# Order of the combined projection, and the place of the long depthwise convolution, the latents' norm and the key's rotation

## The diff under test

The projection's order becomes gated pair, latents, key and dt, xbc, z, in the plan, in TensorE's program and in ScalarE's. All 248 taps of the long convolution run on VectorE inside the projection block, between and after the gated products, and between the pairs of the short convolution. The taps always go in pairs of channel tiles. The output rows overwrite input rows that are used up, and the first two are copied into place at the end. The latents' sums of squares, their norm and the key's rotation move into the projection block too. Attention, SSD and branches have no taps; the layer norm's two steps go to (0, 0, 2) and (0, 1, 0), and some buffers get other places.

```diff
-LN_AFTER = {(1, 1, 0): "mu", (1, 1, 2): "var"}
+LN_AFTER = {(0, 0, 2): "mu", (0, 1, 0): "var"}
...
+CONV_PAIRS = [(0, 1), (2, 3), (4, 5), (6, 7)]
+def conv_rows(K):
+    rows = K.at(A_UIN, KD, UIN)
+    return [rows[:, (k - 2) % KD, 0:UOUT] for k in range(KD)]
...
 def long_convolution(K, dve):
+    uin, first = K.at(A_UIN, KD, UIN), K.at(A_CONV, 2, UOUT)
+    rows = [first[:, 0, :], first[:, 1, :]] + conv_rows(K)[2:]
+    for ms in CONV_PAIRS:
+        K.wait_taken(dve, ("a", ms[1]))
+        if ms[0]:
+            dve.wait_ge(K.S["u_conv_done"], ms[0])
         yield from taps(K, dve, rows, uin, V_UW, V_UB, CW, UOUT, KD, "u_conv_done", ms)
+CONV_GATE, CONV_LATENT, CONV_SCALE, CONV_XBC = 17, 56, 14, 10
...
 def project_in(K, l):
...
         @block.scalar
         def _(act):
+            for m in range(KD):
+                if m >= 2:
+                    K.wait_taken(act, ("a", m - 2))
+                K.wait_full(act, ("gt", m))
+                K.took(nc.scalar.activation(sig[:, m % 2, :], K.bank(("gt", m))[:, 0:TOK], ACT.Sigmoid), ("gt", m))
...
             for t in range(T):
+                K.wait_taken(act, ("cqkv", t))
+                nc.scalar.activation(squares[:, t, 0:Q_RANK], cqkv[:, t, 0:Q_RANK], ACT.Square,
+                                     accum_out=st[:, 16 + t:17 + t])
...
+            act.wait_ge(S["lat_var"], 1)
+            nc.scalar.activation(st[:, 16:22], st[:, 16:22], ACT.Sqrt).then_inc(S["ln_std"], 1)
...
         @block.vector
         def _(dve):
+            conv = long_convolution(K, dve)
...
+            gated(0)
+            gated(1)
+            for m in range(2, KD):
+                convolve(CONV_GATE)
+                gated(m)
+            convolve(CONV_LATENT)
+            dve.wait_ge(S["sq_ready"], 3)
...
+            convolve(CONV_SCALE)
+            dve.wait_ge(S["ln_std"], 1)
+            dve.wait_ge(S["dve_step"], steps(nc.vector.reciprocal(st[:, 16:22], st[:, 16:22])))
+            for t in range(T):
+                nc.vector.tensor_scalar(cqkv[:, t, 0:Q_RANK], cqkv[:, t, 0:Q_RANK], st[:, 16 + t:17 + t], None,
+                                        ALU.mult).then_inc(S["cq_ready"], 1)
...
+            for t in (1, 2):
+                rope(K, dve, krdt[:, t:t + 1, 0:ROPE], krp[:, t:t + 1, NOPE:QK],
+                     turned[:, 32 * t:32 * t + 32].unsqueeze(1), 1, t, "kr_ready" if t == 2 else None)
             for m in range(0, XC, 2):
                 K.wait_taken(dve, ("xbc", m + 1))
                 for _ in taps(K, dve, xbc, xin, V_CW, None, XW, XOUT, 6, "x_conv_done", (m, m + 1)):
                     pass
-            for m in range(0, KD, 2):
-                for j in (m, m + 1):
...
+                convolve(CONV_XBC)
+            for _ in conv:
+                pass
+            dve.wait_ge(S["u_conv_done"], KD)
+            nc.vector.tensor_copy(uin[:, KD - 2:KD, 0:UOUT], K.at(A_CONV, 2, UOUT)).then_inc(S["u_conv_done"], 1)
...
 def attention(K, l):
...
                     K.took(nc.vector.tensor_copy(pT[h % 3][:, 0:512], b[:, :]), (step, h))
-                    for _ in range(CONV_HEAD):
-                        next(K.conv)
...
 def ssd(K, l):
...
-                    for _ in range(CONV_UNIT):
-                        next(K.conv)
...
 def branches(K, l):
...
-                for _ in range(per_block):
-                    next(conv, None)
                 if (br, h, m) in LN_AFTER:
```

More of the change, by code:

```diff
@@ L196, in plan @@
     G.add(("modT", 0), "dve")
+    for m in range(KD):
+        G.add(("gt", m), "act")
+        use(("big", W_GLU + 2 * (m // 4)), ("gt", m))
+        G.add(("a", m), "dve")
+        use(("big", W_GLU + 2 * (m // 4) + 1), ("a", m))
     for t in range(T):
@@ L202, in plan @@
         use(("small", 0), ("krdt", t))
+    for m in range(XC):
+        G.add(("xbc", m), "act")
+        use(("big", W_XBC + m // 4), ("xbc", m))
     for h in range(2):
@@ L206, in plan @@
             use(("big", W_Z + h), ("z", h, t))
[L207 to L214, removed]
     for n in LATE_ATTENTION[:1]:
@@ L795 @@
 A_FREE = A_UIN + KD * UIN
+A_CONV = A_FREE + 9000
 def tokens(t, pad):
@@ L823, in taps, with rope, key_rope_rows @@
             yield
[L826 to L832, removed]
+CONV_PAIRS = [(0, 1), (2, 3), (4, 5), (6, 7)]
+def conv_rows(K):
+    rows = K.at(A_UIN, KD, UIN)
+    return [rows[:, (k - 2) % KD, 0:UOUT] for k in range(KD)]
 def long_convolution(K, dve):
[L836 to L841, removed]
-        yield from taps(K, dve, rows, uin, V_UW, V_UB, CW, UOUT, KD, "u_conv_done", ms)
+    uin, first = K.at(A_UIN, KD, UIN), K.at(A_CONV, 2, UOUT)
[4 more added lines that the diff above has]
+            dve.wait_ge(K.S["u_conv_done"], ms[0])
+        yield from taps(K, dve, rows, uin, V_UW, V_UB, CW, UOUT, KD, "u_conv_done", ms)
+CONV_GATE, CONV_LATENT, CONV_SCALE, CONV_XBC = 17, 56, 14, 10
+def rope(K, dve, src, dst, scratch, heads, t, done=None):
+    nc, S, steps = K.nc, K.S, K.dve_steps
+    C = K.C[:, C_RC + 32 * (t - 1):C_RC + 32 * t].rearrange("p (a b n) -> p a b n", a=2, b=2)
+    Z = K.C[:, C_RS + 32 * (t - 1):C_RS + 32 * t].rearrange("p (a b n) -> p a b n", a=2, b=2)
+    for b in range(2):
+        for a in range(2):
+            s0 = src[:, :, 16 * a + 8 * (1 - b):16 * a + 8 * (1 - b) + 8]
+            o0 = scratch[:, :, 16 * a + 8 * b:16 * a + 8 * b + 8]
+            z0 = Z[:, a, b, :].unsqueeze(1).to_broadcast([P, heads, 8])
+            n = steps(nc.vector.tensor_tensor(o0, s0, z0, ALU.mult))
+    cc = K.C[:, C_RC + 32 * (t - 1):C_RC + 32 * t].unsqueeze(1).to_broadcast([P, heads, ROPE])
+    dve.wait_ge(S["dve_step"], n)
+    n = steps(nc.vector.tensor_tensor(dst, src, cc, ALU.mult))
+    dve.wait_ge(S["dve_step"], n)
+    ins = nc.vector.tensor_tensor(dst, dst, scratch, ALU.add)
+    if done:
+        ins.then_inc(S[done], 1)
+    else:
+        steps(ins)
+def key_rope_rows(K):
+    return K.at(A_FREE + 10880, T, QK), K.at(A_FREE + 10880 + T * QK, HEADS * ROPE)
 def project_in(K, l):
@@ L852, in project_in @@
     sig = K.at(A_FREE + 6 * XIN, 2, TOK)
+    squares = K.at(A_FREE + 4000, T, 512)
+    krp, turned = key_rope_rows(K)
     steps = K.dve_steps
+    st = K.st
     with nc.Block() as block:
@@ L856, in _ @@
         def _(sp):
-            K.load_weights(sp, l, K.chunks.index(("big", W_GLU + 3)) + 4)
+            K.load_weights(sp, l, K.chunks.index(("big", W_Z + 1)) + 4)
         @block.gpsimd
@@ L885, in by_features @@
                 K.full(mm)
+            for m in range(KD):
+                by_features(("gt", m), ("big", W_GLU + 2 * (m // 4)), m % 4)
+                by_features(("a", m), ("big", W_GLU + 2 * (m // 4) + 1), m % 4)
             K.wait_weights(pe, ("big", W_CQKV))
@@ L892, in _ @@
                 by_tokens(("krdt", t), ("small", 0), 64, t)
+            for m in range(XC):
+                by_features(("xbc", m), ("big", W_XBC + m // 4), m % 4)
             for h in range(2):
@@ L908, in _ @@
             for t in range(T):
+                K.wait_taken(act, ("cqkv", t))
+                nc.scalar.activation(squares[:, t, 0:Q_RANK], cqkv[:, t, 0:Q_RANK], ACT.Square,
+                                     accum_out=st[:, 16 + t:17 + t])
+                nc.scalar.activation(squares[:, t, Q_RANK:512], cqkv[:, t, Q_RANK:512], ACT.Square,
+                                     accum_out=st[:, 19 + t:20 + t]).then_inc(S["sq_ready"], 1)
+            for t in range(T):
                 K.wait_full(act, ("krdt", t))
                 K.took(nc.scalar.copy(krdt[:, t, :], K.bank(("krdt", t))[:, 0:64]), ("krdt", t))
[L911 to L915, removed]
+            act.wait_ge(S["lat_var"], 1)
+            nc.scalar.activation(st[:, 16:22], st[:, 16:22], ACT.Sqrt).then_inc(S["ln_std"], 1)
             act.wait_ge(S["pads"], 1)
@@ L931, in _ @@
                     silu(m - 3)
[L932 to L938, removed]
+            for h in range(2):
+                for t in range(T):
+                    if h == 0:
+                        silu(XC - 3 + t)
+                    K.wait_full(act, ("z", h, t))
+                    K.took(nc.scalar.activation(z[:, t, h * 512:(h + 1) * 512], K.bank(("z", h, t))[:, :],
+                                                ACT.Silu), ("z", h, t))
@@ L940, in _, with convolve, gated @@
         @block.vector
         def _(dve):
+            conv = long_convolution(K, dve)
+            def convolve(n):
+                for _ in range(n):
+                    next(conv)
+            def gated(m):
+                K.wait_full(dve, ("a", m))
+                K.wait_taken(dve, ("gt", m))
+                b = K.bank(("a", m))
+                steps(nc.vector.tensor_tensor(uin[:, m, 15:15 + P], b[:, 0:P], sig[:, m % 2, 0:P], ALU.mult))
+                K.took(nc.vector.tensor_tensor(uin[:, m, 30 + P:30 + 3 * P], b[:, P:3 * P], sig[:, m % 2, P:3 * P],
+                                               ALU.mult), ("a", m))
@@ L942, in _ @@
             dve.wait_ge(S["pads"], 1)
```

(45 more changed lines are left out.)

## What the kernel has to compute

```python
def trunk_layer(...):                      # two of them, DEPTH = 2
    h = rmsnorm(x, g_norm1) * (1 + sc1) + sh1
    zin = h @ w_in                         # 1024 -> 512 latents | 32 key | 1024 z | 1536 xbc | 32 dt | 2048 glu
    q_nope, q_rope = mla_queries(zin[..., OFF_CQ:OFF_CKV], g_q_norm, w_uq)   # rmsnorm(cq) @ w_uq
    ckv = rmsnorm(zin[..., OFF_CKV:OFF_KR], g_kv_norm)
    k_rope = zin[..., OFF_KR:OFF_Z]        # rotated for the latent tokens
    o_attn = mla_attention(...) @ w_attn_out
    y_ssd = ssd_bidirectional(...)         # begins with a depthwise convolution of width 5 on xbc, then silu
    o_ssd = rmsnorm(y_ssd * silu(z), g_ssd_norm) @ w_ssd_out
    o_conv = conformer_conv(zin[..., OFF_GLU:N_IN], ...)
    x = x + gt1 * ((g_a * o_attn + g_s * o_ssd + g_c * o_conv) @ w_out)
    x = x + gt2 * peer(...)                # 128 gathered experts for each token

def conformer_conv(glu_in, dw_w, dw_b, ln_g, ln_b, w_pw2):
    a, gt = jnp.split(glu_in, 2, axis=-1)
    u = dwconv(a * jax.nn.sigmoid(gt), dw_w, dw_b)      # depthwise, width 31, 1024 channels
    u = jax.nn.silu(layernorm(u, ln_g, ln_b))
    return u @ w_pw2
```

## The kernel as it stood

| | us |
|---|---|
| device time, median of three | 3693.91 |
| span of the profiled execution | 3692.8 |
| PE busy | 2791.9 (76%) |
| VectorE (DVE) busy | 2106.2 (57%) |
| DVE busy in the taps of both convolutions, both layers (576 instructions) | 347.5 |
| ScalarE (ACT) busy | 845.2 (23%) |
| mean granted TensorE clock | 0.862 |

### One profiled run, no edit

One profiled execution on the slowest core, in us unless ns is written; L12 is line 12 of the kernel. 1 busy time (PEld: TensorE's weight loads), 2 busy tenths in 40 slices (PEclk: granted clock), 3 DMA queues, 4 the chain that ended last, 5 costly groups with the idle time before them and its releaser, 6 DMA issues. The chain is left out here.

```text
span 3692.8 us, 41578 instructions
## 1 busy us (share of the span) xinstructions
PE 2791.9 (76%) x15518; PEld 1309.5 (35%) x15518; DVE 2106.2 (57%) x4861; ACT 845.2 (23%) x1926; POOL 996.0 (27%) x868
## 2 busy tenths in 40 slices
PE   7999799998666655655589997999986665555554
PEld 4555555565211111111145555655641111111111
DVE  1317697146696676555413187961466966765554
ACT  1116611112222111111111175120223221111111
POOL 0000410003454444444300004000035544444442
PEclk9999899999888777777789997999998887677776
DMA  5222522326999999999932315323289999999997
GB/s 212 111 96 80 207 80 91 139 102 259 421 415 418 421 410 418 421 419 418 410 152 91 124 65 194 126 86 120 83 320 420 411 419 421 408 416 421 421 418 315
DMA packets 134635, 1013.91 MB, mean 275 GB/s; under 512 B 15377, under 2 KB 17105, under 8 KB 25373
## 3 DMA queue, kind: packets, MB, share of 16 engines
q0 software_dynamic: 110592, 805.36, 52.8%
q1 hardware_dynamic: 19968, 193.12, 13.9%
q10 hardware_dynamic: 3872, 12.78, 1.0%
HBM read 1007.10 MB, written 4.10 MB: 274 GB/s over the span
## 5 line engine op out<-in xcount | busy, mean ns | idle before, releaser
L2146 DVE CUSTOM_DVE_ANT_0 arena<-arena 128x1024 f32<-128x1024 f32 x768 | 929.0, 1225 | 603.0 <-DMA arena<-in_experts_dram,arena 589.9
L1865 POOL DMA_INDIRECT arena<-in_experts_dram,arena x768 | 887.3, 1155 | 1167.7 <-PE bank L1997 845.9
L1997 PE MATMUL bank<-arena 128*32 128x512 f32 x3072 | 597.3, 918 | 749.4 <-DVE arena L2158 749.4
L1909 ACT COPY arena<-bank 128x512 f32<-128x512 f32 x544 | 318.0, 586 | 946.7 <-PE bank L1980 886.1
L1997 PEld LDWEIGHTS bank<-arena 128*32 128x32 f32 x3072 | 104.2, 142 | 1132.7 <-DVE arena L2158 907.9
L814 DVE SCALAR_TENSOR_TENSOR arena<-arena,vec 128x399 f32<-128x399 f32 (+1 forms) x576 | 347.5, 657 | 5.5 <-PEq L1288 0.6
L1980 PE MATMUL bank<-hn,consts 128*32 128x512 f32 x2240 | 334.6, 728 | 0.0
L883 PE MATMUL bank<-hT,arena 128*128 128x384 f32 x896 | 289.3, 486 | 0.0
L1980 PE MATMUL bank<-arena,consts 128*32 128x512 f32 x2112 | 258.5, 632 | 1.4 <-DVE arena L2111 1.4
L1672 PE MATMUL bank<-hT,arena 128*128 128x384 f32 x768 | 259.3, 491 | 0.0
L883 PEld LDWEIGHTS bank<-hT,arena 128*128 128x128 f32 x896 | 170.2, 190 | 119.1 <-issue 1.0
(11 more groups left out here) (252 smaller groups left out, 3042.2 us busy)
## 6 DMA issues: line engine op xcount, KB each, us to landing
arena<-in_w_big_dram SPq DMA_DIRECT2D x80, 2048.0 KB, 8.7
arena<-sums_scratch ACTq DMA_DIRECT2D x24, 512.0 KB, 7.5
arena<-in_experts_dram,arena POOLq DMA_INDIRECT x768, 13.5
arena<-mod_scratch SPq DMA_DIRECT2D x8, 1024.0 KB, 11.4
arena<-in_w_uq_dram SPq DMA_DIRECT2D x6, 768.0 KB, 4.6
arena<-in_w_ukv_dram SPq DMA_DIRECT2D x2, 1024.0 KB, 4.9
arena<-in_h0T_dram SPq DMA_DIRECT2D x2, 1024.0 KB, 5.4
out_new_state_dram<-arena SPq DMA_DIRECT2D x8, 256.0 KB, 3.4
```

Of the source, the lines that this page charges most:

```text
L1865: nc.gpsimd.indirect_dma_start(row(k), None, io["experts"], bass.IndirectOffsetOnAxis(ap=ei[:, t % 2, column(t, n):column(t, n) + 1], axis ...
L1909: K.took(nc.scalar.copy(spread_h[:, place, c * 512:(c + 1) * 512], K.bank(name)[:, :]), name)
L1997: mm = nc.tensor.matmul(K.ps[ACC[c]][32 * a:32 * a + 32, :], Z[:, j % 2, a, 28 - 4 * r:60 - 4 * r], rw[:, D + c * 512:D + (c + 1) * 512], ...
L2146: nc.vector.tensor_tensor_reduce(out=U_rows, in0=U_rows, in1=spread_h[:, spread_places()[n_use][0], :], scale=1.0, scalar=0.0, op0=ALU.mul ...
```

## Timing with the edit

The edit saved 0.9% of the run time.

The time went from 3689.57 us (median of 4 runs, 3684.77 to 3696.48) to 3654.55 us (median of 4, 3649.88 to 3667.13): ratio 0.991, with a 95% interval from 0.9887 to 0.9932, 35.0 us less. The forecast was 3663 us from 3693.91, 31 us less.

A forecast was written before the change was run, and what follows sets the result against it. TensorE was taken to bound the projection, with VectorE's taps fitting beside it. Gains of 4.5 (entry), 0 (heads), 4 (SSD) and 6.5 us (branches) made 15 a layer, 30 for two: 3663 us, 8 in 10 between 3642 and 3684.

The forecast's parts named there:

- The projection stays as long as it was: Projection: TensorE sets its length, about 209 us; VectorE with 248 taps ends near 248 us, 8 us before TensorE.
- the danger that I named: Projection: taps at 0.67 us put VectorE some 20 us behind TensorE, about 3704 us; slower by over 0.3%: 0.05.
- The entry of attention gives 4.5 us: Start of attention: TensorE no longer waits for the latents' norm, about 4.5 us gained in one layer.
- The heads give nothing: Attention heads: 32 taps go, but TensorE is busy 25.00 of 25 us, so they were filler; no gain.
- SSD gives 4 us: SSD: 12 taps (7 us) leave a VectorE for which TensorE waits 19.7 us; 4 us counted for one layer.
- The branches give 6.5 us: Branches: the 5.5 us wait for the layer norm's sums goes, its neighbourhood at clock 0.86; 6.5 us in one layer.
- no longer comes late: Branches: the layer norm is no longer late, so TensorE's wait of 5.5 us for its sums goes.
- the two confirmed terms: Start of attention and branches: forecast gains of about 4.5 us and 6.5 us for one layer.

## Review

### Why the prediction was right, and where it missed

**The main cause.** The 35 us come in the main from two places at which TensorE waited for VectorE, and not from the projection's new order. In the kernel before, the block of the branches with the layer norm's sums held 12 taps (8.0 us) and two reductions (5.15 us) on VectorE, against 10.3 us of matmuls; TensorE waited 5.48 us in each layer. At the start of attention it waited 3.8 us for the latents' norm and the key's rotation. Behind both waits it ran at half its clock for a while. The kernel before with only 12 taps of each layer moved to an idle stretch took 3674.2 instead of 3691.95 us. With the norm and the rotation moved into the old projection as well it took 3658.91, 33.0 us less, a ratio of 0.9913 where the whole change has 0.991. The intervals of both are 7 to 8 us wide to either side, so a smaller gain in SSD fits beside these two.

**"The projection stays as long as it was": right.** 248 taps came to VectorE there, and the block took 213.7 and 214.0 us, against 214.9 and 214.2. A tap cost 0.55 us, about the 0.56 reckoned from the pairs of the short convolution. VectorE ended 15 us ahead of TensorE, not 8: its taps began at 64.5 us and not at 68, and its work from there took 175 us and not 180. I had also put the start of the block at 47 us and its length at 209; it begins at 41 and lasts 214. So the danger that I named, taps at 0.67 us, did not come: that is the price of rows that go alone, each tap waiting for the one before (16 in 10.69 us), and the change always runs two rows by turns.

**"The entry of attention gives 4.5 us": the mechanism right, the size too small.** The stretch from the projection's last matmul to the first head shrank by 6.9 and 6.6 us, to 37.0; with the latents' norm and the key's rotation alone put back it was 43.6 and 43.4 us again, and the kernel took 3671.09 us against 3654.55. The sum had only the wait. The waits were 3.8 us together in layer 0. Behind the first of them the granted clock was 0.50, and the transposes and the modulation group there took 3.0 us longer (the group alone 3.04 us instead of 1.93). The Trainium skill, "TensorE: Matmul & The Clock Gate", in "HAM oscillation — how this bites in real kernels", tells of the same pattern in a kernel that waits for DMA in every tile: the wait throttles the array, and the work after it starts cold. By that rule a wait costs more than its length, and the trace agrees: 3.8 us of waits went with 6.9 us of time.

**"The heads give nothing": right.** TensorE was busy 25.00 of 25 us there before and after, while VectorE was busy for 21.8 us before and 17.3 after. With the 32 taps put back (and 12 in SSD) the heads took 76.8 us; in the three kernels without taps they took 76.1 to 77.8, and in the four with the old taps as well. So the step from 77.8 before to 76.1 after is not the taps: behind a pause of 1.5 to 1.9 us near the end of the heads the next group took about 3 us in some executions (2.87 before) and 1.75 us in others (the changed kernel), taps or none.

**"SSD gives 4 us": the account half right, some 3 us by the traces.** I counted on 12 taps fewer on a VectorE for which TensorE waited 19.7 us. Of these, 12.7 us are one wait at the start of SSD, before any tap, in which VectorE itself waits for ScalarE, and ScalarE at the end for a reload of sums by DMA; no tap bears on it. It was 13.7 us in the changed kernel and 6.4 to 13.7 in kernels with the same SSD code as before. So for two thirds of it I read a wait for VectorE as VectorE's load. The other waits, 7 us, fall where VectorE works almost without a pause, and there one tap goes into each unit. TensorE's last long wait for VectorE in SSD was 2.6 to 3.7 us in all ten profiled layers with taps; without taps it was 1.5 us or less in five of six layers and 3.7 in the sixth. Before (VectorE, then TensorE):

```profile
463.13 0.68 DVE L1526 TENSOR_TENSOR arena<-arena,bank 128x512 f32<-128x512 f32 x1
463.84 0.64 DVE L814 SCALAR_TENSOR_TENSOR arena<-arena,vec 128x399 f32<-128x399 f32 x1
464.39 0.68 DVE L1532 TENSOR_TENSOR arena<-bank,arena 128x512 f32<-128x512 f32 x1
```

```profile
458.10 2.35 PE L1455 MATMUL bank<-arena 128*128 128x64 f32 x16 [3.30 <-DVE arena L1518]
```

and changed:

```profile
451.32 0.67 DVE L1555 TENSOR_TENSOR arena<-arena,bank 128x512 f32<-128x512 f32 x1
452.03 0.69 DVE L1559 TENSOR_TENSOR arena<-bank,arena 128x512 f32<-128x512 f32 x1
```

```profile
450.94 1.97 PE L1484 MATMUL bank<-arena 128*128 128x64 f32 x16 [1.50 <-DVE arena L1547]
```

Over the layers of the eight profiled kernels SSD took 90.4 us on average with its taps (ten layers) and 87.4 without (six); less the waits for VectorE at its start, 80.4 (78.5 to 82.0) and 77.3 (74.4 to 80.2). That is about 3 us a layer of the 4 forecast. It is a comparison of averages, and no run isolates it: the kernel with 12 taps back in SSD and 32 in the heads took 3661.02 us, 6.5 more than the changed one, which lies within the intervals (0.9919 against 0.991).

**"The branches give 6.5 us": the wait right, its size and its reason not quite.** They gave 8.2 and 9.6 us, counted from their own first matmul (303.5 and 304.8 to 295.3). In layer 0 the account closes: 5.48 us of waiting, then four matmuls of the layer norm with 1.5 us more, then a group with 6.39 us for 5.32, which is 8.0. In layer 1 the start of the block ran slower before as well (a first group of 6.57 against 5.43 us). And I wrote that the layer norm "no longer comes late", as if its early place did it. With its sums put back at their late place the branches took 295.3 us in both layers, no longer than with the early one. The fault was the sum of taps and reductions in one block, and up to 3 us of the wait may be the price of a row of taps without a partner (0.67 against 0.55 us a tap), an estimate that no run tests; with those 12 taps alone taken out of the old kernel it was 295.3 us too.

**The total.** I forecast 30 us: 9 from the entries, 8 from SSD, 13 from the branches. The entries gave 13.5 and the branches 17.7, 31.2 together, and SSD some 6 by the averages above. That is 37 against 35.0 measured, within the scatter. So the two confirmed terms were 9 us too small together, mostly by the slower clock behind each wait, and the SSD term, 2 us too large by the averages, made up for a part of it by luck.

### What to carry to other kernels

Filler on a second engine must be counted block by block of the bounding engine, together with everything else in that block; an average that fits (16 taps in 10.3 us) says nothing of the one block that also holds two reductions. When an exposed wait of TensorE is priced, add the slower clock behind it: here 5.5 us of waiting cost 8, and 3.8 us at the entry 6.9. Before a wait for an engine is put down to that engine's load, look at what it waits for itself at that time. Before a large move is made, ask whether its two or three exposed waits go away with a small one; moving 12 taps, one norm and one rotation gave 33.0 us here, and moving 248 taps and reordering the projection 35.0, which the runs can't tell apart.

### What the runs showed of the hardware

- TensorE's clock after a wait: behind 5.48 us without work, four 399-column matmuls took 3.00 us; without that wait they took 1.50 us. That is the ratio of the two levels, 1.2 and 2.4 GHz, and the granted clock from 616.6 to 623.3 us was 0.50. The group behind took 6.39 instead of 5.32 us, and the next one 5.32 again.
- On VectorE two rows by turns, each tap waiting for the one but one before, go at 0.55 us a tap (17 in 9.35 us). One row alone goes at 0.67 us (16 in 10.69 us). The Trainium skill, "VectorE: DVE Perf Modes", in "The DRAIN you can't avoid", reports eight copies that took equally long with a semaphore after each or only after the last. In the rows of this case every tap has a semaphore too, and what costs 0.12 us an instruction is to wait for the result just written, which alternating hides.
- One added tap in each block of the branches, 0.55 us on VectorE, turned into a new wait of 2.30 us for TensorE some blocks later, ahead of the transposes of the SSD output.
- The same SSD code took between 86.8 and 94.8 us in different executions, and the wait at its start between 6.4 and 13.7 us.
